# Banded attention in a hybrid attention layer: the scores of the two key groups issued as a pair on the upper and lower 64 rows of the array, keys unpadded

## The chip, the cores and the metric

One Trainium2 chip, all 8 of its cores (two dies of four). Each core runs the same program on one element of the batch; nothing is exchanged between cores. The metric is the device time in microseconds of the slowest core. TensorE is PE in the profile (its weight loads are PEld), ScalarE is ACT, VectorE is DVE, GpSimd is POOL, SyncE is SP.

## The reference

One layer of a hybrid trunk, for a batch of 8, 2048 positions, model width 1024. A combined projection of the RMS-normalised input feeds two groups of attention heads. Their outputs are multiplied by SiLU gates, concatenated and projected back, with a residual and a final RMSNorm. Group A is a dense causal latent attention with 4 heads. Group B, which the change is about, is this:

```python
SWA_Q_HEADS, SWA_KV_HEADS, SWA_HEAD_DIM, SWA_WINDOW, SWA_BLOCK = 8, 2, 64, 128, 128
def sliding_window_sink_attention(q, k, v, sinks):       # q (B,S,8,64)  k,v (B,S,2,64)
    ...
    qb = q.reshape(B, nb, SWA_BLOCK, HKV, G, D)           # G = 4 query heads per key head
    kk = with_prev(k)                                     # each 128-block and the one before
    vv = with_prev(v)
    s = jnp.einsum('bnqhgd,bnkhd->bnhgqk', qb, kk).astype(jnp.float32) * scale
    ...
    band = (rel >= 0) & (rel < SWA_WINDOW)
    ...
    p = jax.nn.softmax(jnp.concatenate([s, sink], axis=-1), axis=-1)[..., :-1]
    out = jnp.einsum('bnhgqk,bnkhd->bnqhgd', p.astype(v.dtype), vv)
```

The contraction of a score is over a head dimension of 64. There are two key heads, called key groups here.

## The kernel before

The 2048 positions are worked on in 4 blocks of 512 (`tb` 0 to 3). Per block the program runs, in this order: the rest of the input projection (`sec_inproj_chunks`, `sec_inproj_post`), two small statistics (`sec_stats`), the banded attention (`sec_swa`), the low-rank up-projections (`sec_upproj`), the dense attention (`sec_mla`), then the first chunks of the next block's input projection and the output projection (`sec_outproj`). All tensors of the attention are transposed: head dimension on the partitions, positions along the free dimension.

The order of the work on each engine is the order in which the Python code emits it. Each engine is a queue in that order. A small scheduler (`Sched`) adds semaphore waits from the reads and writes that each emitted operation names. An operation that consists of several matmuls has one semaphore increment, on its last matmul. Matmuls do not wait for matmuls.

In the banded attention a unit is one pair of key group `g` and key block `ks` against one query block of 128 positions and the 4 query heads of that group: a score tile of 128 keys by 4 x 128 queries, which fills one bank of the accumulator memory (`psA`, 4 banks, taken in rotation). The query tile `QsT` has the heads of group 0 on partitions 0 to 63 and those of group 1 on partitions 64 to 127. The key tile `KsT` is stored once per group, each time on 128 partitions, with the other group's 64 partitions zero, so that a full 128-row matmul gives the scores of one group alone. A second matmul, of the identity with the mask `msw_bf`, adds the band mask to the same bank. ACT then takes the exponential of the bank into `PT`. The `pv` part of a unit is two matmuls that read `PT`: the weighted values into `psO` and the row sums into `psL`.

A query block has 4 units (`(g, ks)` = (0, j), (1, j), (0, j+1), (1, j+1)), the very first one 2. So the blocks have 14, 16, 16 and 16 units, 62 in all, numbered from 0 within a block below. `run_pipeline` with `lag=3` emits the scores of unit i, its exponential, and then the `pv` part of unit i-3. After the last unit of a query block, one `pv` part later, the function `fin` emits: DVE adds the sinks to the row sums (`rr`, L619), ACT takes the reciprocal as logarithm and exponential (two ACTIVATE of `rr`), DVE scales `psO` by it (L622), and POOL multiplies into the gate (L625). The reciprocal of the third query block of a block is called recip 3 below, that of the fourth recip 4.

The up-projection that follows puts its results (`QnT`) through the same 4 `psA` banks, and ACT copies them out; those copies stand in ACT's queue behind recip 4.

`KsT` is written at the end of a rotary step (`rope_from_bank`) by POOL, in two operations, one per group. At the start of each later block POOL copies its last 128 positions to the front, and at the very start it is cleared by a memset (L313).

Of the kernel before, what the change touches and what calls it, by code (L numbers as in the profile page):

```python
# [124 lines left out]
def build_nc(debug=None, limit=99, nblocks=NTB, chunks=None, dovs=True):  # L125
# [55 lines left out]
    KnT = sb("KnT", (128, 4, S), BF16)  # L181
    KrT = sb("KrT", (128, S), BF16)
    Vm = sb("Vm", (128, NT, 512), BF16)
    KsT = sb("KsT", (128, 2, 640), BF16)
    Vs = sb("Vs", (128, 5, 2, 128), BF16)

    xst = [sb(f"xst{i}", (128, D), F32) for i in range(2)]
# [316 lines left out]
    def sec_inproj_pre(tb):  # L504
        c0, tcols, t_hT, hT = blk_vars(tb)
        dma(cosT[:], cos_d[:, tcols], [], [tok("cos")], "cos")
        dma(sinT[:], sin_d[:, tcols], [], [tok("sin")], "sin")
        if tb > 0:
            vop("pool", lambda e: e.tensor_copy(KsT[:, :, 0:128], KsT[:, :, 512:640]), [tok("KsT")], [tok("KsT")])
            vop("pool", lambda e: e.tensor_copy(Vs[:, 0, :, :], Vs[:, 4, :, :]), [tok("Vs")], [tok("Vs")])  # L510

    def inproj_kouter(cs):
# [9 lines left out]
    def sec_inproj_chunks(tb, cs, pre_banks=None):  # L522
        c0, tcols, t_hT, hT = blk_vars(tb)

        def inproj_chunk(c):
            if pre_banks is not None and c in pre_banks:
                return pre_banks[c]
            a = nxt("A", 4)
            mm_group([(psA[a][:], w_in_bf[:, kc, c * 128:(c + 1) * 128], hT[:, kc, :], kc == 0, kc == 7)
                      for kc in range(8)], [t_hT] + t_wh0 + (t_wh1 if c > 8 else []), [tA[a]])  # L530
            return a

        for c in cs:
            a = inproj_chunk(c)
            flush_pending()
            if c <= 2:
                act(sq_bf[:, c, :], psA[a][:], AF.Square, [tA[a]], [tok(f"sq_bf{c}")])
                vop("dve", (lambda a, c: lambda e: e.tensor_copy(cq_f[:, c, :], psA[a][:]))(a, c), [tA[a]], [tok(f"cq_f{c}")])
            elif c == 3:
                pend.append(rope_from_bank(a, [(KrT[:, tcols], slice(0, 128))], [tok("KrT")]))  # L540
            elif c <= 7:
                gate_from_bank(a, gate[:, c - 4, :], [tok(f"gate{c - 4}")])
            elif c <= 11:
                pend.append(rope_from_bank(a, [(QsT[:, c - 8, :], slice(0, 128))], [tok("QsT")]))
            elif c == 12:
                pend.append(rope_from_bank(a, [(KsT[0:64, 0, 128:640], slice(0, 64)), (KsT[64:128, 1, 128:640], slice(64, 128))],
                                           [tok("KsT")]))
            else:
                gate_from_bank(a, gate[:, 4 + (c - 13), :], [tok(f"gate{4 + c - 13}")])

# [37 lines left out]
    def sec_swa(tb):  # L588
        c0, tcols, t_hT, hT = blk_vars(tb)
        swa_units = []  # L590
        for jq in range(4):
# [2 lines left out]
            ul = [(g, ks) for ks in (jq, jq + 1) if not (qt == 0 and ks == 0) for g in (0, 1)]  # L594
            qcols = slice(jq * 128, (jq + 1) * 128)
            for u, (g, ks) in enumerate(ul):
                def qk(U, g=g, ks=ks, jq=jq, qcols=qcols):
                    a = nxt("A", 4)
                    mi = 0 if ks == jq + 1 else 1
                    mm_group([(psA[a][:], KsT[:, g, ks * 128:(ks + 1) * 128], QsT[:, :, qcols], True, False),  # L600
                              (psA[a][:], ident_bf[:], msw_bf[:, mi, :], False, True)],
                             [tok("KsT"), tok("QsT"), tok("ident"), tok("msw")], [tA[a]])
                    p = nxt("PT", 4)
                    act(PT[p][:], psA[a][:], AF.Exp, [tA[a]], [tok(f"PT{p}")], scale=SC_SWA)
                    U["p"] = p
# [201 lines left out]
    if debug:  # L807
# [6 lines left out]
                "KrT": (KrT[:], [tok("KrT")]),  # L814
                "Vm": (Vm[:].rearrange("p a b -> p (a b)"), [tok("Vm")]),
                "cn": (cn_bf[:].rearrange("p a b -> p (a b)"), [tok("cn_bf0"), tok("cn_bf1"), tok("cn_bf2")]),
                "KsT": (KsT[:].rearrange("p a b -> p (a b)"), [tok("KsT")]),
                "Vs": (Vs[:].rearrange("p a b c -> p (a b c)"), [tok("Vs")]),
                "rstd4": (rstd4[:], [tok(f"rstd4_{t}") for t in range(NT)]),
                }  # L820
# [122 lines left out]
```

How the kernel before makes its waits and increments, by code:

```python
    def emit(self, eng, engobj, sems, chan_sems):  # L100
        seen = {}
        for o in self.by_eng[eng]:
            waits = {}
            for d in o.deps:
                if d.kind == "c":
                    key, sem, val = ("e", d.eng), sems[d.eng], d.cnt
                else:
                    key, sem, val = ("c", d.chan), chan_sems[d.chan], d.val
                if key not in waits or waits[key][1] < val:
                    waits[key] = (sem, val)
            for key, (sem, val) in waits.items():
                if seen.get(key, 0) < val:
                    engobj.wait_ge(sem, val)
                    seen[key] = val
            ins = o.fn(engobj)
            if o.kind == "c":
                if o.inc:
                    ins.then_inc(sems[eng], 1)
            else:
                ins.then_inc(chan_sems[o.chan], 16)
```

The softmax here doesn't subtract the row's maximum and nothing guards it: scores larger than these inputs give would overflow.

## Time and profile before

| | |
|---|---|
| device time, median of 3 runs | 508.17 us (507.33 to 508.63) |
| profiled execution, slowest core (core 4) | span 509.3 us |
| spans of the 8 cores | 502.9 to 509.3 us, medians of the dies 504.1 and 503.6 us |
| mean granted TensorE clock of core 4 | 0.990 |
| busy share of PE, ACT, DVE, POOL on core 4 | 84%, 58%, 43%, 21% |

The profile is of one execution and gives, beside the span of each core from its first to its last instruction, no other time of that execution. All times in the rows are of core 4, in us from the start of its span; durations called mean are in ns. The ends of matmuls in the profile are modelled: matmuls that follow each other without a gap start every 0.22 us (128x512) while each is shown as 0.38 us long. Starts are what to read.

### The profile page before, as it was taken

Reading aid. Unit: us, or ns where it says so; the run is one execution under the profiler, and the core shown is the slowest. Engines: PE = TensorE matmul, PEld = TensorE weight load, DVE = VectorE, ACT = ScalarE, POOL = GpSimd, SP = SyncE. Lnnn points to the kernel's source line nnn. Section 1 sums busy time; section 2 is a strip of 40 time slices with the busy share of each in tenths; the row PEclk is TensorE's granted clock in tenths of the full one; section 3 lists DMA queues with packets and bytes.
Section 4 is the critical chain, followed back from the end, with each engine's and each line's share of the span. In section 5 each row is a group of like instructions: output and inputs, shape, how many; then the busy total and the mean of one; then the engine's idle time right before and its main releaser. Section 6 shows DMA issues by size and latency. Waiting matters only on the chain.

```text
span 509.3 us, 7549 instructions; the slowest of 8 cores (502.9 to 509.3 us)
## 1 busy us (share of the span) xinstructions
PE 427.9 (84%) x2201; PEld 201.5 (40%) x2244; DVE 219.3 (43%) x332; ACT 293.9 (58%) x557; POOL 107.2 (21%) x104
## 2 busy tenths in 40 slices
PE   0158989677989896889899888999989996999994
PEld 0123344243434442444344433555434442444441
DVE  1454744554556436422655447310556436100026
ACT  1446548467335675685245874887325584677734
POOL 3000262514330024022510033020340015000000
PEclk9999999899999999999999998999999999999998
DMA  7997446025005000340024000440004400000004
GB/s 183 312 330 226 189 59 107 2 90 200 0 35 214 2 0 1 127 163 1 1 82 167 0 3 0 127 164 0 2 0 175 157 1 0 2 0 2 0 1 165
DMA packets 12999, 41.91 MB, mean 82 GB/s; under 512 B 1952, under 2 KB 1952, under 8 KB 12960
## 3 DMA queue, kind: packets, MB, share of 16 engines
q1 hardware_dynamic: 11808, 39.33, 22.9%
q0 software_dynamic: 1152, 2.10, 2.8%
q8 instruction: 19, 0.31, 0.2%
q14 instruction: 20, 0.16, 0.1%
HBM read 35.13 MB, written 8.39 MB: 85 GB/s over the span
## 4 chain that ended last, share of the span: by engine, by line
PE 68%; ACT 10%; DVE 8%; issue 7%; DMA 4%; POOL 2%; DVEq 0%; ACTq 0%; SPq 0%; POOLq 0%
PE psA L258 51%; PE psL L258 8%; PE psO L258 8%; ACT rr L248 2%; DMA xst<-x 2%; DVE xs_bf L478 2%; POOL QrT L414 2%; DMA wst<-cst 1%; ACT PT L248 1%; PE psA L494 1%; DVE t_1 L409 1%; ACT tstat L248 1%; ACT hT L248 1%; ACT Vm L248 1%; ACT th L248 1%
## 5 line engine op out<-in xcount | busy, mean ns | idle before, releaser
L248 ACT ACTIVATE PT<-psA 128x512 bf16<-128x512 f32 (+1 forms) x222 | 113.3, 549 | 24.1 <-PE psA L258 22.2
L258 PE MATMUL psA<-hT,w_in_bf 128*128 128x512 bf16 x532 | 123.3, 385 | 4.2 <-ACT hT L248 1.3
L258 PEld LDWEIGHTS psA<-hT,w_in_bf 128*128 128x128 bf16 x544 | 53.4, 99 | 69.5 <-issue 8.6
L258 PE MATMUL psA<-w_out_bf,gate 128*128 128x512 bf16 x252 | 56.3, 379 | 4.8 <-DVE t_1 L409 4.2
L258 PE MATMUL psO<-PT,Vm 128*128 128x512 bf16 (+3 forms) x155 | 53.5, 346 | 3.7 <-ACT PT L248 3.5
L258 PE MATMUL psA<-QnT,KnT 128*128 128x512 bf16 (+3 forms) x156 | 54.0, 346 | 1.9 <-ACT PT L248 1.7
L258 PE MATMUL psL<-PT,ones_bf 128*128 128x512 bf16 (+3 forms) x158 | 54.3, 347 | 0.3
L258 PE MATMUL psA<-QrT,KrT 128*128 128x512 bf16 (+3 forms) x156 | 53.9, 346 | 0.2
L697 DVE SCALAR_TENSOR_TENSOR rr<-psO,rr 128x512 f32<-128x512 f32 x16 | 11.1, 692 | 97.0 <-ACT rr L248 85.3
L699 POOL TENSOR_TENSOR gate<-rr,gate 128x512 bf16<-128x512 f32 x16 | 21.9, 1366 | 144.2 <-DVE rr L697 144.2
L625 POOL TENSOR_TENSOR gate<-rr,gate 128x512 bf16<-128x512 f32 x16 | 18.5, 1156 | 141.2 <-DVE rr L622 141.2
L248 ACT ACTIVATE abf<-psA 128x512 bf16<-128x512 f32 x40 | 23.4, 597 | 37.4 <-PE psA L258 37.4
L494 PE MATMUL psA<-ident_bf,xs_bf 128*128 128x128 bf16 x128 | 11.4, 241 | 34.0 <-DVE xs_bf L483 33.9
L258 PEld LDWEIGHTS psA<-w_out_bf,gate 128*128 128x128 bf16 x256 | 24.7, 98 | 35.5 <-issue 6.7
L248 ACT ACTIVATE rr<-rr 128x512 f32<-128x512 f32 x48 | 30.2, 628 | 8.9 <-DVE rr L619 5.9
L248 ACT ACTIVATE th<-psA 128x512 f32<-128x512 f32 x32 | 19.1, 597 | 24.3 <-DVE gate L455 19.3
L455 DVE SCALAR_TENSOR_TENSOR gate<-th,psA 128x512 bf16<-128x512 f32 x32 | 22.0, 687 | 23.9 <-ACT th L248 23.9
L258 PE MATMUL psL<-w_kvup_bf,ones_bf 128*128 128x512 bf16 x85 | 29.9, 390 | 0.0
L258 PE MATMUL psA<-QsT,KsT 128*128 128x512 bf16 x62 | 23.5, 378 | 4.1 <-ACT tstat L248 3.2
L258 PE MATMUL psO<-PT,Vs 128*128 128x512 bf16 x62 | 23.5, 379 | 3.9 <-ACT PT L248 3.7
L258 PE MATMUL psA<-cn_bf,w_qup_bf 128*128 128x512 bf16 x64 | 20.3, 401 | 5.4 <-ACT QnT L248 4.4
L248 ACT ACTIVATE th<-xst 128x1024 bf16<-128x1024 f32 x8 | 8.4, 1055 | 28.3 <-DVE xst L746 28.3
(98 smaller groups left out, 605.4 us busy)
## 6 DMA issues: line engine op xcount, KB each, us to landing
xst<-x SPq DMA_DIRECT2D x24, 512.0 KB, 4.6
wst<-x SPq DMA_DIRECT2D x8, 512.0 KB, 5.5
out<-xst SPq DMA_DIRECT2D x8, 512.0 KB, 3.1
out<-wst SPq DMA_DIRECT2D x8, 512.0 KB, 2.6
Vm<-w_in SPq DMA_DIRECT2D x6, 560.0 KB, 15.0
KnT<-w_in SPq DMA_DIRECT2D x6, 560.0 KB, 10.7
wst<-w_in SPq DMA_DIRECT2D x4, 560.0 KB, 13.2
w_out_bf<-w_out POOLq DMA_DIRECT2D x8, 256.0 KB, 9.7
```

Of the source, the lines that this page charges most:

```text
L248: return e.activation(out_ap, in_ap, func, **kw)
L258: ins = e.matmul(o, l, r, start=st, stop=sp_)
L409: vop("dve", lambda e: e.tensor_tensor(t1[st][:], psA[a][:], cosT[:], ALU.mult), [tA[a], tok("cos")], [tok(f"t1_{st}")])
L414: vop("pool", (lambda dap, psl: lambda e: e.tensor_tensor(dap, t1[st][psl, :], t2[st][psl, :], ALU.add))(dap, psl), [tok(f"t1_{st}"), tok( ...
L455: vop("dve", lambda e: e.scalar_tensor_tensor(dest_ap, th[s_][:], 1.0, psA[a][:], ALU.add, ALU.mult), [tok(f"th{s_}"), tA[a]], writes)
L478: vop("dve", lambda e: e.scalar_tensor_tensor(xs_bf[sl][:], xst[sl][:], 1.0, xst[sl][:], ALU.mult, ALU.mult, accum_out=ssq[:, t:t + 1]), [ ...
L494: ins = e.transpose(psT[:, kc * 128:(kc + 1) * 128], xs_bf[sl][:, kc * 128:(kc + 1) * 128], ident_bf[:])
L625: vop("pool", lambda e: e.tensor_tensor(gate[:, 4:8, qcols], rr[r][:].rearrange("p (i q) -> p i q", q=128), gate[:, 4:8, qcols], ALU.mult) ...
L697: vop("dve", lambda e: e.scalar_tensor_tensor(rr[r][:], psO[o][:], 0.5, rr[r][:], ALU.mult, ALU.mult), [tO[o], tok(f"rr{r}")], [tok(f"rr{r ...
L699: vop("pool", lambda e: e.tensor_tensor(gate[:, h, :], rr[r][:], gate[:, h, :], ALU.mult), [tok(f"rr{r}"), tok(f"gate{h}")], [tok(f"gate{h ...
```

## The change

The key tile is stored once, with group 0 on partitions 0 to 63 and group 1 on partitions 64 to 127, as the projection delivers it. The scores of the two groups of one key block are issued together: a matmul that uses only rows 0 to 63 of the array (keys and queries of group 0), one that uses only rows 64 to 127 (group 1), into two different banks, and then the two mask matmuls, on all 128 rows. The four matmuls are one operation, with one semaphore increment on the last. The exponentials and `pv` parts are emitted as before.

```diff
-    KsT = sb("KsT", (128, 2, 640), BF16)
+    KsT = sb("KsT", (128, 640), BF16)
...
-            vop("pool", lambda e: e.tensor_copy(KsT[:, :, 0:128], KsT[:, :, 512:640]), [tok("KsT")], [tok("KsT")])
+            vop("pool", lambda e: e.tensor_copy(KsT[:, 0:128], KsT[:, 512:640]), [tok("KsT")], [tok("KsT")])
...
-                pend.append(rope_from_bank(a, [(KsT[0:64, 0, 128:640], slice(0, 64)), (KsT[64:128, 1, 128:640], slice(64, 128))],
-                                           [tok("KsT")]))
+                pend.append(rope_from_bank(a, [(KsT[:, 128:640], slice(0, 128))], [tok("KsT")]))
...
-                def qk(U, g=g, ks=ks, jq=jq, qcols=qcols):
-                    a = nxt("A", 4)
-                    mi = 0 if ks == jq + 1 else 1
-                    mm_group([(psA[a][:], KsT[:, g, ks * 128:(ks + 1) * 128], QsT[:, :, qcols], True, False),
-                              (psA[a][:], ident_bf[:], msw_bf[:, mi, :], False, True)],
-                             [tok("KsT"), tok("QsT"), tok("ident"), tok("msw")], [tA[a]])
+                def qk(U, g=g, ks=ks, jq=jq, qcols=qcols, grp=grp):
+                    if g == 0:
+                        banks = [nxt("A", 4), nxt("A", 4)]
+                        grp["banks"] = banks
+                        mi = 0 if ks == jq + 1 else 1
+
+                        def pair(e):
+                            for gg in (0, 1):
+                                hs = slice(gg * 64, gg * 64 + 64)
+                                e.matmul(psA[banks[gg]][:], KsT[hs, ks * 128:(ks + 1) * 128], QsT[hs, :, qcols],
+                                         start=True, stop=False)
+                            e.matmul(psA[banks[0]][:], ident_bf[:], msw_bf[:, mi, :], start=False, stop=True)
+                            return e.matmul(psA[banks[1]][:], ident_bf[:], msw_bf[:, mi, :], start=False, stop=True)
+                        sch.op("pe", pair, reads=[tok("KsT"), tok("QsT"), tok("ident"), tok("msw")],
+                               writes=[tA[banks[0]], tA[banks[1]]])
+                    a = grp["banks"][g]
                     p = nxt("PT", 4)
                     act(PT[p][:], psA[a][:], AF.Exp, [tA[a]], [tok(f"PT{p}")], scale=SC_SWA)
```

What moves on PE, in the second block (`tb` 1), from the `pv` part of unit 0 on. Before:

```order
L258 MATMUL psO0<-PT2,Vs 128x512 [waits sem_act]
L258 MATMUL psL0<-PT2,onesg_bf 128x512
L258 MATMUL psA2<-QsT,KsT 128x512
L258 MATMUL psA2<-msw_bf,ident_bf 128x512
L258 MATMUL psO0<-PT3,Vs 128x512 [waits sem_act]
L258 MATMUL psL0<-PT3,onesg_bf 128x512
L258 MATMUL psA3<-QsT,KsT 128x512
L258 MATMUL psA3<-msw_bf,ident_bf 128x512
```

And after the change, at the same place:

```order
L258 MATMUL psO0<-PT2,Vs 128x512 [waits sem_act]
L258 MATMUL psL0<-PT2,onesg_bf 128x512
L605 MATMUL psA2<-QsT,KsT 128x512 [waits sem_act]
L605 MATMUL psA3<-QsT,KsT 128x512
L607 MATMUL psA2<-msw_bf,ident_bf 128x512
L608 MATMUL psA3<-msw_bf,ident_bf 128x512
L258 MATMUL psO0<-PT3,Vs 128x512
L258 MATMUL psL0<-PT3,onesg_bf 128x512
L258 MATMUL psO0<-PT0,Vs 128x512 [waits sem_act]
L258 MATMUL psL0<-PT0,onesg_bf 128x512
```

The scores of unit 5 (bank `psA3`) have moved ahead of the `pv` part of unit 1, and two `pv` parts now stand between one pair and the next. The number of matmuls is the same. ACT and DVE have the same rows in the same order in both kernels. On POOL two operations have become one, here at the end of the rotary steps ahead of the first block. Before:

```order
L414 TENSOR_TENSOR QsT<-t_1 128x512
L414 TENSOR_TENSOR QsT<-t_0 128x512
L414 TENSOR_TENSOR KsT<-t_1 64x512 x2
L790 DMA w_out_bf<-w_out 128x1024 x8
L625 TENSOR_TENSOR gate<-rr,gate 128x4x128 x4
```

And after (the line numbers behind the edit are 9 higher):

```order
L414 TENSOR_TENSOR QsT<-t_1 128x512
L414 TENSOR_TENSOR QsT<-t_0 128x512
L414 TENSOR_TENSOR KsT<-t_1 128x512
L799 DMA w_out_bf<-w_out 128x1024 x8
L634 TENSOR_TENSOR gate<-rr,gate 128x4x128 x4
```

What moved is that the eight weight transfers which POOL issues here stand one operation earlier in its queue.

## Rows read from the trace of the kernel before

**Rows 1.** The page: span, busy time of each engine, granted clock by slices
```profile
span 509.3 us, 7549 instructions; the slowest of 8 cores (502.9 to 509.3 us)
...
PE 427.9 (84%) x2201; PEld 201.5 (40%) x2244; DVE 219.3 (43%) x332; ACT 293.9 (58%) x557; POOL 107.2 (21%) x104
...
PEclk9999999899999999999999998999999999999998
```

**Rows 2.** Chain of waits, second block: start us, us, what
```profile
186.63 0.46 ACT PT L248
187.13 0.64 ACT rr L248
...
189.19 0.69 DVE rr L619
189.96 0.64 ACT rr L248
...
191.22 0.59 ACT QnT L248
191.94 0.61 PE psA L258 x2
```

**Rows 3.** Groups of instructions, scores and masks: xcount | busy us, mean ns
```profile
L258 PE MATMUL psA<-QsT,KsT 128*128 128x512 bf16 x62 | 23.5, 378 | 4.1 <-ACT tstat L248 3.2 <-DVE Vs L563 0.8
```

**Rows 4.** Timeline of PE, banded attention of the second block: start us, us
```profile
176.01 0.38 PE L258 MATMUL psO<-PT,Vs 128*128 128x512 bf16 x1 [0.93 <-ACT PT L248]
176.22 0.38 PE L258 MATMUL psL<-PT,onesg_bf 128*128 128x512 bf16 x1
176.44 0.38 PE L258 MATMUL psA<-QsT,KsT 128*128 128x512 bf16 x1
176.66 0.38 PE L258 MATMUL psA<-msw_bf,ident_bf 128*128 128x512 bf16 x1
176.87 0.38 PE L258 MATMUL psO<-PT,Vs 128*128 128x512 bf16 x1
...
185.50 0.38 PE L258 MATMUL psO<-PT,Vs 128*128 128x512 bf16 x1
```

**Rows 5.** Timeline of ACT, the same stretch
```profile
175.27 2.54 ACT L248 ACTIVATE PT<-psA 128x512 bf16<-128x512 f32 x5
178.05 0.60 ACT L248 ACTIVATE PT<-psA 128x512 bf16<-128x512 f32 x1 [0.24 <-PE psA L258]
...
180.27 1.34 ACT L248 ACTIVATE rr<-rr 128x512 f32<-128x512 f32 x2
181.52 2.25 ACT L248 ACTIVATE PT<-psA 128x512 bf16<-128x512 f32 x4
...
187.13 1.35 ACT L248 ACTIVATE rr<-rr 128x512 f32<-128x512 f32 x2
```

**Rows 6.** Timeline of DVE, the same stretch, around recip 3
```profile
186.34 0.69 DVE L619 TENSOR_TENSOR rr<-psL,sinkbc_s 128x512 f32<-128x512 f32 x1 [0.54 <-PE psL L258]
188.58 0.69 DVE L622 SCALAR_TENSOR_TENSOR rr<-psO,rr 128x512 f32<-128x512 f32 x1 [1.55 <-ACT rr L248]
```

**Rows 7.** Timeline of PEld and PE, first block, a restart after a wait
```profile
74.74 0.10 PEld L258 LDWEIGHTS psA<-QsT,KsT 128*128 128x128 bf16 x1 [1.31 <-issue]
...
74.77 0.38 PE L258 MATMUL psA<-QsT,KsT 128*128 128x512 bf16 x1 [0.84 <-ACT tstat L248]
```

**Rows 8.** Timeline of PE, dense attention, transposes between matmuls
```profile
207.78 0.38 PE L258 MATMUL psL<-PT,ones_bf 128*128 128x512 bf16 x1
208.00 0.61 PE L494 MATMUL psA<-ident_bf,xs_bf 128*128 128x128 bf16 x8
208.45 0.38 PE L258 MATMUL psA<-QnT,KnT 128*128 128x512 bf16 x1
```

**Rows 9.** Timeline of POOL ahead of the first block, and its memset of the keys
```profile
2.17 1.16 POOL L313 MEMSET KsT<- 128x1280 bf16 x1
...
64.29 1.27 POOL L414 TENSOR_TENSOR QsT<-t_0 128x512 bf16<-128x512 f32 x1 [0.68 <-DVE t_0 L411]
66.17 2.67 POOL L414 TENSOR_TENSOR KsT<-t_1 64x512 bf16<-64x512 f32 x2 [0.61 <-DVE t_1 L411]
68.79 4.42 POOL L790 DMA_DIRECT2D w_out_bf<-w_out  x8
81.69 1.15 POOL L625 TENSOR_TENSOR gate<-rr,gate 128x512 bf16<-128x512 f32 x1 [8.48 <-DVE rr L622]
```

More of the change, by code:

```diff
@@ L816, in build_nc @@
                 "cn": (cn_bf[:].rearrange("p a b -> p (a b)"), [tok("cn_bf0"), tok("cn_bf1"), tok("cn_bf2")]),
-                "KsT": (KsT[:].rearrange("p a b -> p (a b)"), [tok("KsT")]),
+                "KsT": (KsT[:], [tok("KsT")]),
                 "Vs": (Vs[:].rearrange("p a b c -> p (a b c)"), [tok("Vs")]),
```

## The prediction, made before the changed kernel ran

> **What bounds the kernel now.** I read the page first: PE is busy 84% of the span and its clock is granted at its full level nearly throughout [rows 1]. That is an average over stages, so I then followed the chain of waits through the stage that is changed. In the second block it runs through PE matmuls up to the last scores, then leaves PE: exponential at 186.63, recip 3 at 187.13, DVE's row sum at 189.19, recip 4 at 189.96, the copy of `QnT` at 191.22, and only then PE again, at 191.94 [rows 2]. So what the end of this stage is worth is what it moves recip 3 by. Whatever PE wins or loses after that is swallowed by the wait for `QnT`.
>
> What sets recip 3? PE's timeline: from 176.01, `pv` of unit 0, one matmul starts every 0.216 us (176.01, 176.22, 176.44, 176.66, 176.87), and `pv` of unit 11 starts at 185.50 [rows 4]. In between lie 11 `pv` parts and 11 score steps, 44 matmuls: 9.49 / 44 = 0.216. There is no gap: PE is the bound of the stage. The start of it, 176.01, is not PE's: PE waited 0.93 for the first exponential [rows 4], which stands behind the statistics on ACT and starts at 175.27 [rows 5]. The change leaves it where it is. `pv` of unit 11 is the last of the third query block. Behind it come DVE's row sum at 186.34, 0.84 later, 0.69 long [rows 6], and then recip 3 at 187.13 [rows 5], 0.10 after that sum ends. So recip 3 sits directly on PE's pace.
>
> ACT is not far behind. An exponential costs (2.54 - 0.60) / 4 = 0.485, and recip 1 to the next exponential is 181.52 - 180.27 = 1.25 [rows 5]. For a query block that is 4 x 0.485 + 1.25 = 3.19, against 16 x 0.216 = 3.46 on PE. From recip 1 to recip 3 it took 187.13 - 180.27 = 6.86 for two query blocks. If ACT never waited it would be 6.38. So even a free PE saves only 0.48 of each such pair of query blocks.
>
> **The change, part by part.** The 62 score matmuls [rows 3] become 31 pairs. What is added and removed:
>
> Concurrency. If the two halves of a pair run at the same time, a pair takes 0.216 instead of 0.432. A pair with its masks is then 3 x 0.216 = 0.648 of PE. No row shows two matmuls side by side. The bounds are 0 and 0.216 saved per pair. I take 0.216, since the two use different rows of the array and different banks, and the tile of the first is not waited for by anything in the code.
>
> Switches. Every matmul of the kernel now uses the array as 128*128, as the shape column says [rows 3, 4]. A pair needs two changes of that shape, from full to half rows and back. I call the time that PE loses at one such change s. The trace has none, so it is bounded. From below: PE changes to transposes and back in the dense attention without losing anything (207.78, 208.00, then 8 x 0.056 to 208.45 [rows 8]), hence s = 0. From above: PE waits until the last matmul has left the array. A matmul is shown 0.379 long (mean of 378 [rows 3]) and the next starts 0.216 after it, a tail of 0.163. Then a weight load that could not be fetched ahead costs 0.03 more: after a wait the load starts at 74.74 and its matmul at 74.77 [rows 7]. So s is 0 to 0.19. A transpose is another way to use the array but not another division of it, so neither row is near. I take the middle, 0.09.
>
> One increment for the pair. The first exponential of a pair is released only by the last mask of the pair, but PE works on, and four banks hold two pairs. A pair needs two free banks at once. The exponential that frees the second starts two exponentials ahead of the pair that needs it, so I cost this at nothing. Its cover is the lag of three units. The pair of units 2 and 3 waits for both statistics banks, but PE is idle until 176.01 anyway.
>
> Sum for a block of 16 units. Between `pv` 0 and `pv` 11 stand, after the change, 11 `pv` parts and 6 pairs (units 4 to 15, since the pair of units 14 and 15 now precedes `pv` 11): 11 x 0.432 + 6 x (0.648 + 2s) = 8.64 + 12s, against 9.49. The shift of recip 3, and so of the stage's end, is -0.85 + 12s. In the first block, with 14 units, it is `pv` 9 that closes the third query block: 9 x 0.432 + 5 x (0.648 + 2s) = 7.13 + 10s against 18 x 0.432 = 7.78, so -0.65 + 10s. Over the four blocks: 3 x (-0.85 + 12s) - 0.65 + 10s = **-3.2 + 46s**. It is bounded from below by ACT: recip 1 comes after `pv` 3, which has 3 `pv` parts and 2 pairs ahead (2.59 + 4s, against 2.59 before), so a block shifts by no less than -0.48 + 4s, in all about -1.8 at s = 0, or -2.3 if a wait or two of ACT ahead of recip 1 goes as well. With s = 0.09: -3.2 + 4.1 = **+0.9 us**. The sum is zero at s = 0.07.
>
> POOL. The two 64-partition writes of the keys, 2.67 together, become one of 128 partitions, which costs what the `QsT` write costs, 1.27 [rows 9]. Behind them in POOL's queue stand the eight transfers of `w_out`, ended by 73.2, and then nothing until 81.69 [rows 9]. They are needed by the output projection of the first block, tens of us later. In the later blocks the write is followed by idle time too. The memset of 1.16 at the start [rows 9] halves, long ahead of the first use. All of it hides behind PE's projection. Without that cover it would be a gain of 1.4 per block. Nothing is added for it.
>
> Result: the profiled span of 509.3 [rows 1] would become 510.2. The median of the runs, 508.17, is 1.1 below that span. The sum is a difference, so I put it on the median: 508.2 + 0.9 = **509.1 us**.
>
> A rule that speaks against the change: the Trainium skill, TensorEngine Tiling (Array Packing), Key Properties, says that changing the tiling mode, not just the tile, drains TensorE. What a drain costs the page does not say, and no row here shows one. Taken literally it is the rival below with s near 0.163 to 0.19, and the sum would be +4.3 to +5.5 in place of +0.9. The same section says that different tiles can compute in parallel, which would make the saving of 0.216 per pair hold. No row of this kernel shows that either.
>
> **The rivals.**
>
> *Whole tail at each switch (slower).* The array must be empty at both ends of a pair: s = 0.163 to 0.19, with 62 switches. For it: two matmuls of different division share the column outputs, and the tail of 0.163 is there in every row. Against it: the transposes slip in without a gap [rows 8]. Price -3.2 + 46 x 0.163 = +4.3, to +5.5: **512.5 to 513.7**. It decides from s = 0.10 up, where the sum passes +1.5.
>
> *No cost of a switch (faster).* s = 0 to 0.02. For it the transposes [rows 8], and the weight loads that run under the matmuls before them. Then ACT is the bound and gives -1.8 to -2.3: **505.9 to 506.4**. [...]
>
> *The halves do not overlap.* The change then does not do what it says: each pair is 0.216 longer than I took, 23 such pairs stand ahead of recip 3 in the four blocks, +5.0. With s = 0 that is +1.8, 510.0; with s = 0.09 it is +5.9, 514.1. For it only that no row shows an overlap.
>
> *Banks.* If the pair waited for its second bank, PE would stand still once per pair, up to one exponential, 0.485. By the count above the exponential lies well over 1 us ahead, so I give it no chance of its own.
>
> **How the numbers follow.** About 0.3% (1.5 us) is what a measurement of this kernel can tell from no change. Chances: forecast, s from 0.02 to 0.10, 0.38; whole tail, 0.30; no cost, 0.26; no overlap, 0.06. Faster by over 0.3% is the no-cost case, 0.26. Within 0.3% is the forecast, 0.38. Slower takes the whole tail and no overlap, 0.36. Own range of the forecast: 506.7 to 509.7. The range that holds the time 8 times in 10 leaves out the upper end of the slow cases and the very lowest of the fast one: **506.0 to 513.4**.
>
> **What would show it.** In PE's timeline of the changed kernel, in the second block: the two halves of a pair should start within about 0.03 of each other (0.216 if they do not overlap). From the start of the matmul ahead of a pair to its first half should be 0.216 + s, and so from the second half to the first mask. `pv` 11 should start 9.7 after `pv` 0 (9.49 now; 10.6 with the whole tail, 9.0 where ACT bounds). Recip 3 should start about 12.1 after the first exponential (11.86 now), and the wait of PE for `QnT` behind the stage should stay. If the exponentials follow each other without gaps while PE waits for them, ACT has become the bound. The prediction is wrong if s is well off 0.09, above all if the two switches of a pair cost differently, or if the halves interfere with each other while streaming.

## The result, and the profile after

Before: 507.75 us median (506.56 to 508.63, 4 runs). Changed: 512.69 us median (511.08 to 513.07, 4 runs). The ratio is 1.0089, 95% interval 1.0060 to 1.0118: the change makes the kernel slower by 0.9%, some 4.5 us (the medians differ by 4.9). A later set of runs of the same two kernels gave 1.0071 (1.0049 to 1.0094). Runs in which the cores of a die stood at a clearly lower clock for the whole execution (0.82 in one run of the kernel before, 577.84 us) are left out of every median, mean and ratio in this document. The time lies inside the stated range of 506.0 to 513.4, but not where the likeliest case had it (509.1, no measurable change).

The page of the changed kernel, beside [rows 1]:

```profile
span 511.3 us, 7568 instructions; the slowest of 8 cores (505.4 to 511.3 us)
...
PE 437.8 (86%) x2244; PEld 199.4 (39%) x2244; DVE 219.4 (43%) x332; ACT 294.7 (58%) x557; POOL 101.3 (20%) x100
...
PEclk9999989888999998999999999999999997999999
```

The busy shares say little: they are averages over stages with different limits. The clock line says more: six slices stand below 9 here, three before. The two pages are of different cores, so here are the slowest core and the medians of the dies of the changed kernel. Before, core 4 stood at 0.990, and the medians of both dies were 0.993:

```profile
core 1: 511.3 us, clock 0.971
...
die 0 (median of its cores): 507.0 us, clock 0.979
die 1 (median of its cores): 506.4 us, clock 0.986
```

Now the stage itself. PE's timeline in the second block of the changed kernel (core 1), two pairs and the `pv` parts around them, beside [rows 4]:

```profile
178.58 0.38 PE L258 MATMUL psO<-PT,Vs 128*128 128x512 bf16 x1
178.80 0.38 PE L258 MATMUL psL<-PT,onesg_bf 128*128 128x512 bf16 x1
179.11 0.39 PE L605 MATMUL psA<-QsT,KsT 64*128 64x512 bf16 x2
179.43 0.39 PE L607 MATMUL psA<-msw_bf,ident_bf 128*128 128x512 bf16 x1
179.66 0.38 PE L608 MATMUL psA<-msw_bf,ident_bf 128*128 128x512 bf16 x1
179.87 0.38 PE L258 MATMUL psO<-PT,Vs 128*128 128x512 bf16 x1
...
180.52 0.38 PE L258 MATMUL psL<-PT,onesg_bf 128*128 128x512 bf16 x1
180.83 0.39 PE L605 MATMUL psA<-QsT,KsT 64*128 64x512 bf16 x2
```

Two matmuls with half the rows (64*128) are shown together with a length of 0.39, the length of one: they start within 0.01 us of each other. The halves do run side by side. The gap to them from the matmul ahead is 0.31 in place of 0.216, and from them to the first mask 0.32. So a pair pays two switches, of 0.095 and 0.10 (a switch is a change between full-row and half-row use of the array, as in the prediction). From one pair to the next it takes 180.83 - 179.11 = 1.72 us. Before, the same eight matmuls took 8 x 0.216 = 1.73. In the steady state the change wins nothing that can be seen.

The weight loads of the same stretch differ at a switch too:

```profile
178.58 0.10 PEld L258 LDWEIGHTS psL<-PT,onesg_bf 128*128 128x128 bf16 x1
179.10 0.10 PEld L605 LDWEIGHTS psA<-QsT,KsT 64*128 64x128 bf16 x2 [0.42 <-issue]
179.43 0.10 PEld L607 LDWEIGHTS psA<-msw_bf,ident_bf 128*128 128x128 bf16 x1 [0.23 <-issue]
179.44 0.10 PEld L608 LDWEIGHTS psA<-msw_bf,ident_bf 128*128 128x128 bf16 x1
```

In a stream of one division the load of the next weights starts with the matmul ahead of it (178.58, and 179.44 for the second mask). At a change of division it starts only with its own matmul (179.10 for 179.11, 179.43 for 179.43). That the late load is the cause of the lost 0.1 us is not shown; the two stand at the same place.

The chain of waits through the end of the stage, same core, beside [rows 2]:

```profile
187.15 0.23 PE psL L258
187.61 0.70 DVE rr L628
188.39 0.64 ACT rr L248
...
192.49 0.59 ACT QnT L248
```

The first exponential is at 176.12 here:

```profile
176.12 2.05 ACT L248 ACTIVATE PT<-psA 128x512 bf16<-128x512 f32 x4
178.47 1.08 ACT L248 ACTIVATE PT<-psA 128x512 bf16<-128x512 f32 x2 [0.29 <-PE psA L608]
180.19 1.09 ACT L248 ACTIVATE PT<-psA 128x512 bf16<-128x512 f32 x2 [0.64 <-PE psA L608]
```

From it the row sum of recip 3 comes 187.61 - 176.12 = 11.49 later (11.07 before, from [rows 5, 6]), and `QnT` 16.37 later (15.95 before, from [rows 2, 5]). That holds in every block of 16 units on every core whose clock is at its full level in that stage. In the first block `QnT` comes at 14.64 against 14.23. So the stage is 0.41 to 0.42 longer in each of the four blocks, 1.7 us in all. That is not 4.5.

### The profile page after: what moved, and what is told of

Same layout as the page of the kernel before. It is cut to its first block, busy times and chain, and to the rows that moved or that the text cites. A ratio compares the mean times of both kernels' runs of the same rounds, so it can differ in the third digit from the quotient of the medians.

```text
span 511.3 us, 7568 instructions; the slowest of 8 cores (505.4 to 511.3 us)
## 1 busy us (share of the span) xinstructions
PE 437.8 (86%) x2244; PEld 199.4 (39%) x2244; DVE 219.4 (43%) x332; ACT 294.7 (58%) x557; POOL 101.3 (20%) x100
## 4 chain that ended last, share of the span: by engine, by line
PE 70%; ACT 10%; DVE 8%; issue 7%; DMA 3%; POOL 1%; DVEq 0%; ACTq 0%; SPq 0%; POOLq 0%
PE psA L258 48%; PE psL L258 9%; PE psO L258 8%; ACT rr L248 2%; DVE xs_bf L478 2%; DMA xst<-x 2%; PE psA L605 2%; PE psA L607 2%; DMA wst<-cst 1%; ACT tstat L248 1%; PE psA L494 1%; DVE t L409 1%; DVE rr L628 1%; PE psA L608 1%; POOL QrT L414 1%
## 5 line engine op out<-in xcount | busy, mean ns | idle before, releaser
L258 PE MATMUL psO<-PT,Vm 128*128 128x512 bf16 (+3 forms) x160 | 56.4, 353 | 4.1 <-ACT PT L248 4.1
L258 PE MATMUL psA<-QnT,KnT 128*128 128x512 bf16 (+3 forms) x160 | 56.3, 352 | 1.3 <-ACT PT L248 1.1
L258 PE MATMUL psA<-QrT,KrT 128*128 128x512 bf16 (+3 forms) x160 | 56.1, 351 | 0.0
L258 PE MATMUL psL<-PT,ones_bf 128*128 128x512 bf16 (+3 forms) x160 | 56.0, 353 | 0.0
L411 DVE TENSOR_TENSOR t<-psA,sinT_s 128x512 f32<-128x512 f32 x40 | 27.6, 689 | 13.2 <-PE psA L258 13.0
L258 PE MATMUL psL<-w_kvup_bf,ones_bf 128*128 128x512 bf16 x88 | 32.1, 402 | 0.0
L409 DVE TENSOR_TENSOR t<-psA,cosT_s 128x512 f32<-128x512 f32 x40 | 27.4, 685 | 9.9 <-ACT abf L248 8.6
```

Of the source, the lines that this page charges most:

```text
L258: ins = e.matmul(o, l, r, start=st, stop=sp_)
L409: vop("dve", lambda e: e.tensor_tensor(t1[st][:], psA[a][:], cosT[:], ALU.mult), [tA[a], tok("cos")], [tok(f"t1_{st}")])
L411: vop("dve", lambda e: e.tensor_tensor(t2[st][:], psA[b][:], sinT[:], ALU.mult), [tA[b], tok("sin")], [tok(f"t2_{st}")])
```

## Where the rest was: TensorE's clock

Two stretches of core 0, at the front of the first block's banded attention and behind the second's. Columns: the stretch, its length, busy time of PE, PEld, DVE, ACT and POOL with the number of instructions, granted clock, busy share of the DMA engines, GB/s. Changed kernel:

```profile
69.00:73.00 4.00, 2.51 (x10) 0.61 (x10) 1.44 (x3) 3.99 (x8) 0.00 (x0) 0.83 1.04 147
...
188.50:192.50 4.00, 2.61 (x9) 0.86 (x10) 2.20 (x5) 2.13 (x4) 1.16 (x1) 0.82 0.00 0
```

The mean clock is 0.83 and 0.82 there, and 1.00 in the same stretches of core 0 before: part of each stretch ran at the lower level (1.2 GHz in place of 2.4). What PE did before it fell is seen in its timeline, core 0, changed kernel, first block:

```profile
69.07 0.39 PE L605 MATMUL psA<-QsT,KsT 64*128 64x512 bf16 x2 [0.56 <-DVE Vs L562]
69.39 0.39 PE L607 MATMUL psA<-msw_bf,ident_bf 128*128 128x512 bf16 x1
69.62 0.38 PE L608 MATMUL psA<-msw_bf,ident_bf 128*128 128x512 bf16 x1
71.08 0.39 PE L605 MATMUL psA<-QsT,KsT 64*128 64x512 bf16 x2 [1.08 <-ACT tstat L248]
71.41 0.43 PE L607 MATMUL psA<-msw_bf,ident_bf 128*128 128x512 bf16 x1
71.63 0.63 PE L608 MATMUL psA<-msw_bf,ident_bf 128*128 128x512 bf16 x1
72.60 0.59 PE L258 MATMUL psO<-PT,Vs 128*128 128x512 bf16 x1 [0.34 <-ACT PT L248]
```

It waited 0.56, ran a pair, and waited 1.08 for the statistics. From the second mask on the matmuls are shown about 0.6 long in place of 0.38. A stage of the changed kernel whose front is caught like this is 1.0 to 1.6 us longer, and 2.8 where the stretch at the lower level lasted twice as long: on core 2 the third block's row sum of recip 3 comes 13.03 after the first exponential in place of 11.48.

Was PE less busy ahead of the fall? The next rows are stretches of 4 us that end 0.27 ahead of the first exponential of the first block, in six kernels, all still at full clock. In order: changed; before; the changed order with full rows; the same with one score matmul less at the front; the changed kernel with its halves issued twice; half rows in the order of before (core 1; the others core 0). The kernels are those of the experiments below.

```profile
67.60:71.60 4.00, 2.31 (x14) 0.78 (x13) 0.96 (x4) 3.21 (x5) 0.00 (x0) 1.00 1.01 113
68.46:72.46 4.00, 3.03 (x16) 0.89 (x13) 0.96 (x4) 3.20 (x5) 1.35 (x3) 1.00 1.09 158
66.82:70.82 4.00, 2.40 (x14) 0.93 (x13) 0.96 (x4) 3.21 (x5) 1.36 (x3) 1.00 0.97 172
67.27:71.27 4.00, 2.19 (x13) 0.75 (x11) 0.96 (x4) 3.20 (x5) 1.35 (x3) 1.00 0.97 168
69.45:73.45 4.00, 2.52 (x17) 0.71 (x15) 0.96 (x4) 3.20 (x5) 0.00 (x0) 1.00 1.13 142
66.98:70.98 4.00, 3.29 (x16) 1.05 (x13) 0.96 (x4) 3.21 (x5) 0.00 (x0) 1.00 1.08 179
```

PE was busy 2.31 us of the 4 in the changed kernel and 3.03 before. But its busy time does not put the kernels in the order of their low fronts in the table below: the last one is the busiest (3.29) and has 10, the fourth the least busy (2.19) and has one.

I counted the stretches at the lower level from the clock record in the traces, over all 8 cores, without the last 10 us of the run. Front is a stretch that starts within 8 us of a stage's first exponential, behind is one that starts 8 to 25 us after it. With 4 stages on 8 cores there are 32 fronts in a profile. The time at the lower level is summed over the 8 cores. The last two columns are a mean and a median over all timed runs of a kernel (4 to 22 runs of 8 cores), so they don't hang on one profile.

| kernel | low stretches: front, behind, other | at the lower level, us | mean clock, all runs | median core span, us |
|---|---|---|---|---|
| before | 1, 7, 0 | 27 | 0.991 | 504.3 |
| changed | 9, 18, 2 | 116 | 0.982 | 507.0 |
| changed, again | 7, 18, 0 | 102 | 0.983 | 506.8 |
| pairs, full rows | 0, 12, 1 | 51 | 0.990 | 505.9 |
| pairs, full rows, again | 0, 13, 0 | 48 | 0.989 | 506.0 |
| changed, fillers at the end | 8, 10, 2 | 68 | 0.987 | 507.2 |
| changed, all fillers | 0, 8, 8 | 55 | 0.992 | 505.1 |
| pairs, full rows, all fillers | 0, 7, 3 | 34 | 0.993 | 505.4 |
| before, fillers at the end | 5, 0, 4 | 31 | 0.993 | 504.3 |
| before, all fillers | 0, 0, 2 | 7 | 0.995 | 503.7 |
| halves issued twice | 0, 17, 3 | 79 | 0.987 | 510.6 |
| half rows, unpaired | 10, 8, 11 | 154 | 0.983 | 517.0 |
| changed, `pv` ahead of the pair | 11, 11, 1 | 89 | 0.986 | 507.5 |
| full rows, less at the front | 1, 15, 1 | 68 | 0.988 | 506.4 |

The counts and the time at the lower level are from the one profile of each kernel. How far chance moves them shows in the kernel before: it had 1 low front, and with fillers at its end alone, where nothing at the front was edited, 5.

## The experiments

My theory after the result had two parts. A: the order of the pairs makes the stage longer, while the half rows just pay for their switches. C: the half rows bring the clock down more often. Rivals: the switches are the loss and order is free (B), and the low clocks of the first profile were chance (D).

**1. The changed order with full rows.** The padded keys and 128-row matmuls of before, in the pairs of after:

```diff
-                                hs = slice(gg * 64, gg * 64 + 64)
-                                e.matmul(psA[banks[gg]][:], KsT[hs, ks * 128:(ks + 1) * 128], QsT[hs, :, qcols],
+                                e.matmul(psA[banks[gg]][:], KsT[:, gg, ks * 128:(ks + 1) * 128], QsT[:, :, qcols],
```

> The changed order (pairs, one increment, masks behind both scores), but with the padded keys and full 128-row matmuls as before: no half rows, no switch of the array's division. By counting, pv 11 of a 16-unit block starts 11 x 0.432 + 6 x 0.864 = 9.9 us after pv 0, as in the changed kernel (9.91), against 9.49 before: recip 3 about 12.3 us after the first exponential (12.27 changed, 11.86 before). Theory A (the order alone makes the stage longer, and the half rows pay their switches just back): the quiet stages are like the changed kernel's. Clock: if the low-clock stretches come from the longer wait of PE behind the stage, there are as many as in the changed kernel (28 over the 8 cores, against 8 before) and the time is 511 to 513 us; if they come from the half rows themselves, there are about 8 and the time is before + 1.7, about 509.5. Rival B (the switches cost the time, order is free): the time is that of before, within 0.5 us.

Measured: ratio 1.0017 (1.0000 to 1.0035). There were 13 low stretches, between the 28 and the 8 that the expectation set against each other. Repeated beside the changed kernel:

> The changed order with padded keys and full rows, a second time, beside the changed kernel on one chip. Theory A+C: quiet stages 11.55 us, 8 to 14 low-clock stretches, ratio 1.001 to 1.004, and 0.4 to 0.8% faster than the changed kernel. Rival D: the same time as the changed kernel within 0.2%.

Measured: 1.0018 (1.0003 to 1.0033), 509.92 us. The timeline of the first of these two runs, second block of core 3:

```profile
179.01 0.38 PE L258 MATMUL psL<-PT,onesg_bf 128*128 128x512 bf16 x1
179.23 0.59 PE L605 MATMUL psA<-QsT,KsT 128*128 128x512 bf16 x2
179.66 0.38 PE L607 MATMUL psA<-msw_bf,ident_bf 128*128 128x512 bf16 x1
179.88 0.38 PE L608 MATMUL psA<-msw_bf,ident_bf 128*128 128x512 bf16 x1
```

No switch (0.22 ahead of the pair), no overlap (0.43 for it): from the `psL` matmul ahead to the second mask 0.87, against 0.86 in the changed kernel (179.66 - 178.80). The row sum of recip 3 comes 11.56 after the first exponential and `QnT` 16.44, 0.07 later than in the changed kernel. So the lengthening of the stage is the order's (A): it is there without any switch. B falls. The half rows even win 0.07 per block. But this kernel is only 0.2% slower than before, where the changed one is 0.7 to 0.9% slower.

**2. The changed kernel again.**

> The changed kernel unaltered, on the same chip and beside the same runs of before as the next three. Theory A+C (the stage is 0.41 to 0.42 us longer per block by its order, and the half rows bring more low-clock stretches of TensorE): a ratio to before of 1.006 to 1.011, quiet stages again 11.48 us from the first exponential to the row sum of recip 3 (11.07 before), and over 20 low-clock stretches on the 8 cores ahead of the last 10 us. Rival D (the 28 stretches of the first profile were chance): a number near 8 to 12 and a ratio of about 1.004.

Measured: 1.0071 (1.0049 to 1.0094), 513.04 us. 25 low stretches, mean clock 0.983 over 6 runs. Beside the full-row kernel on the same chip it is slower by 2.7 us by the ratios and 3.1 by the medians (513.04 against 509.92), though its stage is 0.07 shorter. D falls, C stands.

**3. Fillers in the wait for `QnT`.** In the changed kernel and, as a control, in before:

```diff
-            keep_warm()
+            keep_warm(5 if ch == 3 else 1)
```

> The changed kernel with 4 more filler matmuls (0.86 us) behind the fourth chunk of the up-projection, where PE waits about 1.5 us for the copies of QnT. Theory A (longer wait, so TensorE's clock falls to its lower level there more often): the low-clock stretches near 188, 298 and 420 us go, and the time falls by 1 to 2 us, to about 511. Rival (the half rows or chance set the clock): the stretches stay, time unchanged or up to 0.5 us longer.

Measured: 1.0059 (1.0036 to 1.0083). The low stretches behind the stage fell from 18 to 10, not to none, and the 8 at the front stayed, as nothing was done for them. The interval overlaps that of the changed kernel. It is a miss for the expected gain of 1 to 2 us: inconclusive.

> Control for the run with fillers: the kernel before with the same 4 filler matmuls (0.86 us) in its wait of 1.1 us. Before has 8 low-clock stretches over 8 cores, 5 of them behind the banded attention. If fillers remove them: 0 to 1 us faster than before, 507 to 507.8. If fillers only delay: 0 to 1 us slower.

Measured: 1.0027 (0.9996 to 1.0059). Also inconclusive: the stretches behind the stage went (7 to 0), 5 came at the front and 4 elsewhere. All 5 fronts are of full-row matmuls in the order of before, so low fronts are not the half rows' alone.

**4. Half rows, not paired.** The order of before, each score one half-row matmul:

```diff
-                    mm_group([(psA[a][:], KsT[:, g, ks * 128:(ks + 1) * 128], QsT[:, :, qcols], True, False),
+                    hs = slice(g * 64, g * 64 + 64)
+                    mm_group([(psA[a][:], KsT[hs, ks * 128:(ks + 1) * 128], QsT[hs, :, qcols], True, False),
```

> The order of before (scores, mask, pv per unit), but each score is a single 64-row matmul on the unpadded keys. No two halves side by side. With s = 0.095 per switch a unit costs 4 x 0.216 + 0.19 = 1.05 us in place of 0.86: pv 11 comes 11 x 1.05 = 11.6 us after pv 0 (9.49 before), recip 3 is 2.1 us later per block, in all 3 x 2.1 + 1.7 = 8 us and what the clock adds: 516 to 518 us. If a switch cost nothing by itself and the 0.31 and 0.32 of the changed kernel came from the two halves together, the time would be that of before.

Measured: 1.0291 (1.0259 to 1.0323), 524.51 us, above the expected 516 to 518. Core 2, second block:

```profile
183.31 0.38 PE L258 MATMUL psL<-PT,onesg_bf 128*128 128x512 bf16 x1
183.62 0.39 PE L258 MATMUL psA<-QsT,KsT 64*128 64x512 bf16 x1
183.94 0.39 PE L258 MATMUL psA<-msw_bf,ident_bf 128*128 128x512 bf16 x1
```

The same 0.31 and 0.32, now for a single half: the price belongs to the change of division. The stage is longer by 13.38 - 11.07 = 2.31 to the row sum (2.1 expected) and by 2.5 to `QnT` (2.1 in the first block), 9.6 us in all. What is above that goes with the clock again, 154 us at the lower level over the cores. At that level a switch costs more too:

```profile
178.22 0.63 PE L258 MATMUL psL<-PT,onesg_bf 128*128 128x512 bf16 x1
178.79 0.61 PE L258 MATMUL psA<-QsT,KsT 64*128 64x512 bf16 x1
```

From `psL` to the half it is 0.57, where matmuls of one kind start 0.43 apart at that level, so s = 0.14 there.

**5. The halves twice.**

```diff
-                            for gg in (0, 1):
+                            for it, gg in enumerate((0, 1, 0, 1)):
...
-                                         start=True, stop=False)
+                                         start=True, stop=(it < 2))
```

> The changed kernel, but the two half-row matmuls of each pair are issued twice in a row (the first time with a result that the second overwrites): two more half-row matmuls per pair, no more switches. If the two halves of a pair run side by side, a pair grows by 0.216 us and the row sum of recip 3 comes 11 to 12 x 0.108 = 1.3 us later than in the changed kernel (12.8 after the first exponential), the time grows by 5 us and what the clock adds: ratio 1.017 to 1.022. If they run one after the other, a pair grows by 0.43, the row sum comes 2.6 us later, ratio about 1.03. If the time per pair grows by far less than 0.216, part of the 0.31 and 0.32 was a cost that overlaps with streaming.

Measured: 1.0130 (1.0093 to 1.0167), below the expected 1.017 to 1.022. Core 0, second block:

```profile
180.04 0.38 PE L258 MATMUL psL<-PT,onesg_bf 128*128 128x512 bf16 x1
180.35 0.61 PE L605 MATMUL psA<-QsT,KsT 64*128 64x512 bf16 x4
180.89 0.39 PE L607 MATMUL psA<-msw_bf,ident_bf 128*128 128x512 bf16 x1
```

Four halves take 0.54 where two took 0.32: the added pair costs 0.22, one matmul's time for two. The overlap is complete. The switch ahead is 0.31 as before. The row sum comes at 12.78 (12.8 expected). The time grew by less than 5 us, by 3.0 over the changed kernel by the ratios. There are fewer low stretches (20 against 25 to 29), none of them at the front, and the mean clock is 0.987 against 0.983; that this makes the difference is likely but was not tried apart.

**6. Fillers in all waits.** 4 behind the first pair of each block, 2 behind the second, and the 4 of experiment 3:

```diff
+                        if jq == 0 and ks == (1 if tb == 0 else 0):
+                            keep_warm(4)
+                        elif (jq, ks) == ((1, 1) if tb == 0 else (0, 1)):
+                            keep_warm(2)
```

> The changed kernel with filler matmuls in all waits of the stage: 4 behind the first pair of each block (wait of 1.0 us for the statistics), 2 behind the second (wait of 0.6 us for the first exponential), and 4 more in the wait for QnT as in the earlier run with fillers. Theory E (the low clock comes from PE's waits and the half rows together; filling the waits keeps the clock): the stretches that start 0 to 4 us ahead of the stage's first exponential or near 188, 298, 420 us fall to below 10 in all, and the ratio to 1.003 to 1.005, near that of the full-row run. Rival F (fillers do not help, what counts is what happens between the waits): over 15 stretches, ratio as the changed kernel's.

Measured: 1.0019 (1.0005 to 1.0033), 509.97 us against 513.04 for the changed kernel on the same chip. This is the decisive run. The stage is the same (11.48, 16.36), PE has more to do, nothing else was edited, and the loss over before falls from 3.6 us to 1.0. The mean clock goes from 0.983 to 0.992. No stretch at the front is left. At the places that the expectation named there are 8, below the 10 it allowed. Another 8 stand elsewhere, on four cores 31 and 41 us behind the first block's first exponential, so there are 16 in all. The ratio is lower than the 1.003 to 1.005 expected.

The same fillers with full rows:

> The changed order with padded keys and full rows, with the fillers of the run with fillers front and end. With the clock held in both, this kernel and the half-row kernel with fillers differ only in half rows and switches: row sum of recip 3 at 11.55 against 11.48 us. Theory (a pair's switches pay back its overlap): the same time as the half-row kernel with fillers, ratio 1.001 to 1.003, within 0.15% of it. If half rows cost something besides clock and switches, this kernel is 0.3% or more faster than that one (1.0019 there).

Measured: 1.0011 (0.9997 to 1.0025). With the clock held, half rows and full rows cannot be told apart in time. By the ratios the fillers gain 2.6 us with half rows and, as far as runs on two chips can be compared, 0.4 with full rows.

And in the kernel before, with 3 and 4 fillers in its two front waits:

> Control and candidate: the kernel before with fillers in the three waits of the stage (3 behind unit 1, 4 behind unit 3, 4 more in the wait for QnT), nothing else. Theory E says that fillers work by keeping the clock; before has only 6 to 8 low-clock stretches in or right behind the stage, none at its front, so there is little to win: ratio 0.998 to 1.001 and 4 to 8 stretches. If fillers won time in another way, this kernel would gain as much as the changed one did from them (0.5%).

Measured: 0.9986 (0.9962 to 1.0010). Only 2 low stretches are left, both 18 us ahead of the first block's first exponential. No gain over before can be claimed, though it has the lowest ratio of all kernels here, and a gain of 0.5% is outside the interval. It is also the fairer base for the two kernels with fillers: on the same chip the full-row pairs with fillers are 0.25% slower than it (1.0011 against 0.9986), 1.3 us, and the changed kernel with fillers 0.33%, 1.7 us, on another chip. So with fillers on both sides the pairs cost 1.3 to 1.7 us, not 1.0.

**7. `pv` ahead of the pair.** The changed kernel with PE's order altered: at even i, `pv` of unit i-3 is emitted before the pair.

```diff
+        for i in range(n_s):
+            if i % 2 == 0 and i >= 3:
+                swa_units[i - 3]["pv"](swa_units[i - 3])
+            swa_units[i]["qk"](swa_units[i])
+            if i % 2 == 1 and i >= 3:
+                swa_units[i - 3]["pv"](swa_units[i - 3])
```

> The changed kernel, but PE runs the pv part of unit i-3 ahead of the pair of units i and i+1 instead of behind it; all other engines keep their order. By counting, pv 11 then starts 11 x 0.432 + 5 x 0.84 = 9.0 us (in place of 9.9) after pv 0, and the row sum of recip 3 falls from 11.48 to about 10.6 us. But the last pair moves back by 0.43, its two exponentials stand ahead of recip 3 on ACT, and recip 3 and QnT stay within 0.15 us of the changed kernel's (QnT 16.2 to 16.4 us after the first exponential, 15.95 before). So: the time of the changed kernel, ratio 1.005 to 1.010. If instead QnT comes 0.4 us earlier and the time falls by 1.5 us or more, the cost of order lay in the place of pv 11 alone.

Measured: 1.0099 (1.0081 to 1.0116). The row sum of recip 3 did come earlier, at 10.98 (10.6 expected), but `QnT` came at 16.69, later than the 16.36 of the changed kernel. I had left out ACT's waits for the later pairs. Core 2, second block, ahead of recip 3:

```profile
179.49 1.07 ACT L248 ACTIVATE PT<-psA 128x512 bf16<-128x512 f32 x2
180.94 1.09 ACT L248 ACTIVATE PT<-psA 128x512 bf16<-128x512 f32 x2 [0.39 <-PE psA L608]
```

The last pair's exponentials now bound recip 3, as expected, and more than expected. So the order's price isn't moved away by turning the two steps round. The kernel before was close to this limit already: recip 3 starts 0.50 after the last exponential [rows 2], where ACT's steps follow each other every 0.49 without a wait.

**8. Half rows, or less to stream?** Full rows, with one score matmul left out in the first two pairs of each block:

```diff
-                            for gg in (0, 1):
+                            for gg in ((0,) if front else (0, 1)):
```

> What at the front of the stage brings TensorE's clock down: the half rows and their switches, or only that two overlapped halves leave PE 0.216 us less to stream per pair? The full-row pair kernel, with the score matmul of group 1 left out in the first two pairs of each block (that part of the scores is not computed, its bank holds the mask alone), so that PE streams three 512-column matmuls per pair there, as long as the changed kernel does with its overlapped halves. Theory G (less streaming between the waits is enough): 5 to 9 low-clock stretches at the fronts of the stage over the 8 cores, as in the changed kernel (9 and 7; full rows 0 and 0), ratio 1.003 to 1.006. Rival H (the half rows or the switches do it): none at the fronts, the same 12 or so behind the stage, ratio 1.000 to 1.003. The stage stays at 11.55 us from the first exponential to the row sum of recip 3 where the clock is full.

Measured: 1.0031 (1.0004 to 1.0057), mean clock 0.988 over 10 runs. One low stretch at the front, in the third block of the one core that also had one 18 us ahead of the first block's first exponential. So in the order of the pairs less streaming alone does not do what the half rows do (9 and 7). But the clock is a little below that of the full-row kernel (0.989 to 0.990), and the interval holds both expectations. In experiment 5, half rows that stream longer bring none at the front. So in this order it takes both: half rows, and little to stream between waits.

That is no rule for other orders. The single halves of experiment 4 leave PE the busiest ahead of the fall and have 10 low fronts, and the kernel before with fillers at its end has 5 without a half row. The full-row kernels also keep the two writes of the keys on POOL; experiments 5 and 6 have the one write of the changed kernel and no low front, so that write does not do it by itself. What in the half rows lowers the clock, the halves themselves or the gaps at their switches, stays open. It was not tried apart.

## Why the prediction was right and where it was not

Concurrency: right. The halves start within 0.01 us, and a second pair of halves adds 0.22.

Switches: s was taken as 0.09 between 0 and 0.19. It is 0.095 and 0.10, at a gap where the weight load is not fetched ahead. The rule on draining in the Trainium skill (TensorEngine Tiling (Array Packing), Key Properties) is borne out as far as that: there is a loss at each change of mode. The loss is smaller than the whole tail of 0.163 that I had set as its literal reading, so that rival falls, and with it the two cases at s = 0 and at no overlap.

One increment and banks: no wait for a bank is seen, as said. ACT did not become the bound. It waits 0.64 ahead of a pair in the steady state. The prediction put recip 3 on DVE's row sum alone. In the kernel before, the last exponential stands ahead of it in ACT's queue and released it at about the same time: 187.13 is 0.50 after that exponential's start and 0.10 after the sum's end. In the changed kernel only the sum is left, and recip 3 waits 0.28 for it.

The sum for the stage: -3.2 + 46s with s = 0.0975 gives +1.3. With a mask pitch of 0.225 in place of 0.216, once per pair, 23 x 0.009 = 0.2 comes on top. Measured: 4 x 0.41 to 0.42 = +1.7. `pv` 11 was to start 9.7 after `pv` 0 and recip 3 about 12.1 after the first exponential; it was 9.9 (186.77 - 176.86) and 12.27.

What failed is that the sum had no term for the clock. I read the granted clock as full nearly throughout [rows 1] and took it as given, and no rival had it either. When the waits are filled and the stage stays, the time falls by 2.6 us by the ratios (1.0071 to 1.0019) and 3.1 by the medians (513.04 to 509.97): that is the missing term, and the larger part of the loss of 3.6 to 4.5 us. The rest, 0.9 to 1.0 us over before, is the order's, as the full-row kernel shows without half rows (1.0018) and the filled one with them (1.0019); against before with fillers of its own it is 1.3 to 1.7. The chance for "slower", 0.36, rested on a dearer switch or on halves that do not overlap. Slower was right, and its reason was another one. That the range held the time was luck: it had been drawn wide for a dearer switch.

The 1.7 us of the stage also do not arrive whole. In the medians of the core spans the full-row pairs cost 1.6 to 1.7 us (505.9 and 506.0 against 504.3), of 4 x 0.49 = 1.9 in the stage. On cores at full clock, from the first exponential of the first block to that of the second it is 98.66 before, 98.86 with full-row pairs and 98.45 in the changed kernel, so the added 0.41 of that stage has become a gain of 0.21. From the third block to the fourth it is 121.14 and 121.56: there the 0.42 arrives whole.

POOL: taken as nothing. It is no loss, and in the first block it goes with a gain: the changed kernel makes 0.41 on the full-row pairs there (98.45 against 98.86), of which its shorter stage is 0.07. See the pause below.

## What to carry to other kernels

Pairing half-row matmuls saved one matmul's time per pair here and paid two switches of about 0.1 us. With 512 columns and full-row matmuls in between, nothing is left. By the 0.22 us that a further pair added in experiment 5, it should pay where several half-row pairs stand together between two switches; no run here tried that for useful work. When two steps are merged into one on the bound engine, look at what used to stand between them and who waits for it: here it was a row sum, 0.41 us later in each block. And where an engine's clock depends on how it is used, count the clock among the costs of an edit that leaves it less to do around its waits. Fillers in those waits tell the clock's part from the rest, if the kernel before gets them too.

## What the runs showed of the hardware that I had not expected

The granted clock fell at the front of the stage in 9 and 7 of the 32 stages of the changed kernel and in none with full rows in the same order, though PE was busy for nearly the same time ahead of it (2.31 and 2.40 us of 4 in the rows above). In the order of before, with full rows, it fell in 1 and 5.

A pause of POOL moves with the program. Before, core 5, the rotary writes of `QrT` in the first block:

```profile
91.26 1.27 POOL L414 TENSOR_TENSOR QrT<-t_0 128x512 bf16<-128x512 f32 x1 [2.81 <-DVE t_0 L411]
93.03 1.27 POOL L414 TENSOR_TENSOR QrT<-t_1 128x512 bf16<-128x512 f32 x1 [0.49 <-POOL QrT L414]
94.44 1.27 POOL L414 TENSOR_TENSOR QrT<-t_0 128x512 bf16<-128x512 f32 x1
```

Changed, core 5:

```profile
91.79 2.69 POOL L414 TENSOR_TENSOR QrT<-t 128x512 bf16<-128x512 f32 x2 [2.53 <-DVE t L411]
95.01 2.68 POOL L414 TENSOR_TENSOR QrT<-t 128x512 bf16<-128x512 f32 x2 [0.53 <-POOL QrT L414]
```

A gap of about half a microsecond with nothing that POOL waits for stood behind the first of the four writes and now stands behind the second. `QnT` of that block came 0.41 later than before, but the last `Vm` copy 0.2 earlier, and the next block's first exponential 98.4 us after this one's in place of 98.7. POOL has 100 instructions in place of 104, and one of those gone stood ahead of this place. The full-row pairs, with PE in the changed order and 104 instructions on POOL, have the gap behind the first write again (0.49 us on core 3), and the changed kernel with fillers, with 100, behind the second (0.51). So it goes with the key writes and not with the order on PE. That it hangs on the place of an instruction in the program is a guess; no run tested it.
